# A two-block transformer kernel on one core: MLP first products 512 columns wide, and layer 1 with its queries ahead of its keys

## The chip, the cores and the metric

The kernel runs on one core of a Trainium2 chip. Its time is device time in microseconds (us) of one execution. The engines that matter are TensorE (PE: matmuls, with the weight loads as PEld beside them), VectorE (DVE), ScalarE (ACT), GpSimd (POOL) and SyncE (SP), which issues the weight loads as DMAs. The granted clock of TensorE stands in the profile as a share of full speed: 1.00 is 2.4 GHz, 0.5 is 1.2 GHz.

## The reference: six layers on 256 tokens

A first block of two layers works on 256 latent tokens `x` and 256 context tokens `ctx` (d = 1024): layer 0 mixes by pooling, layer 1 by attention with 8 query heads and 2 key/value heads. A second block of four layers works on `x` alone (differential, sparse, forgetting and again differential attention). Each layer ends in an MLP of hidden width 4096 with a squared relu, so there are six: MLP 0 on 512 tokens, MLP 1 to MLP 5 on 256. All of it is float32.

```python
def sq_relu_mlp(h, w_in, w_out):
    return jnp.square(jax.nn.relu(h @ w_in)) @ w_out

for i in range(DEPTH):                       # first block; mixer of layer 0: pool, of layer 1: attention
    h_lat = modulate(rms_norm(x, g_mix_pre[i]), sh1, sc1)
    h_ctx = modulate(rms_norm(ctx, g_mix_pre[i]), csh1, csc1)
    ...
    x = x + gt1 * rms_norm(y_lat, g_mix_post[i])
    m_lat = sq_relu_mlp(modulate(rms_norm(x, g_mlp_pre[i]), sh2, sc2), w_mlp_in[i], w_mlp_out[i])
    x = x + gt2 * rms_norm(m_lat, g_mlp_post[i])

# layer 1: q for x alone; k and v for x and ctx; rms_norm of each q and k head; rotary on x; softmax over 512 keys
q_l, k_l, v_l = qkv_project(h_lat, w_qkv, g_q, g_k)
q_c, k_c, v_c = qkv_project(h_ctx, w_qkv, g_q, g_k)
```

## The kernel before, in words

**Products.** Each large float32 product is three matmuls of rounded operands: a value is held as a high part (`hi`) and the rest (`lo`), and high by high, high by low and low by high are added in PSUM (`three`). All matmuls are issued by one helper, so they stand under one line (L475).

**Weights.** They come in chunks of 1 MB (128 x 2048 float32), in the order of a list (`plan`), on SP's queue into 5 raw slots; the load of chunk n + 5 starts when PE has used chunk n. ACT copies a chunk to its high part (`hi<-raw`, L1221), DVE subtracts that for the low part (`raw_split<-raw,hi`, L1807). Both are called by `split_to(n)`, from fixed places in each engine's program; there are 4 slots for split chunks.

**Order.** Each engine has a program of its own, written in the order in which it runs, and waits on semaphores for the others (`w.wait_ge(*at(...))`, raised by `.then_inc(*mark(...))`). PSUM has 8 banks of 128 x 512 float32; `freed[bank]` names the event that PE waits for before it writes a bank again.

**MLP 1 to 5** (`mlp`): the hidden width is done in quarters of 4 chunks. For a chunk, PE makes two 128-wide hidden tiles (j = 0, 1), each from 8 k-steps of three 256-column matmuls (`hidden_tile`), both into halves of one bank; four banks (4 to 7) take turns. ACT copies the bank through relu (L1327), DVE squares it (L1898), ACT copies the high part (L1329), DVE subtracts for the low part (L1900). The second products (`rows_product`, 512 columns) of a quarter follow the next quarter's first products. The relu copy frees the bank.

**MLP 0** has both token sets: in its last quarter each of 4 chunks is multiplied with x's and ctx's four token tiles before the next chunk, and the sums of all four tiles come to their end with the last chunk.

**Layer 1** (`layer1_attention`). The residual of MLP 0 and the next norm are the tails: squares on ACT (L1241), an inverse root on POOL (L2491, L2493), then DVE makes a diagonal matrix of the roots (`diag`, L1844), and PE turns the normed rows to columns by matmuls with it (`to_cols`, `psum<-diag,x_rows`). ACT and DVE split these columns (the blocks: L1279, L1286; L1854, L1861). Then key/value columns are projected for x, then for ctx, and the queries of x in two halves of 4 heads. Each half then goes through its head norm (8 squares on ACT, a root on POOL, 8 scales on ACT, L1475), the rotation on DVE (`rotate`, L2048 to L2055), and transposes on PE. Then comes the loop over 16 score units (8 heads x 2 token tiles), and the output product `attn1`.

Of the kernel before, what the change touches and what calls it, by code (L numbers as in the profile page):

```python
# [14 lines left out]
P = 128  # L15
# [156 lines left out]
def _build(nc, A, out, ctx):  # L172
# [99 lines left out]
    plan_half_k(A["w_qkv"][0], 1024, 1536)  # L272
    plan_half_k(A["w_qkv"][0], 0, 1024)
# [97 lines left out]
    slim_h, slim_l = hcols_split(SEQ)  # L371
    y0_rows = work[:, 8192:12288].rearrange("p (i d) -> p i d", i=4)
# [8 lines left out]
    COLS_BANK = {"mlp0.0": 4, "mlp0.1": 0, "attn1.0": 4, "attn1.1": 4, "mlp1": 4}  # L381
# [17 lines left out]
    p1_cols = scratch1.rearrange("p (i k n) -> p i k n", i=2, k=AT)  # L399
    units = HQ * TT  # L400
# [69 lines left out]
    def tensor_program(e, w):  # L470
# [123 lines left out]

        def mlp(key, cols_key):
            cols = (slim_h, slim_l)
# [87 lines left out]

        def layer0_mlp():
# [10 lines left out]
            for q in range(QUARTERS):  # L696
                for n in range(KT // 2):
# [10 lines left out]
                    if n < MLP0_HALVES[q]:  # L708
# [7 lines left out]
                        half_modulation(layer, m, ch)  # L716
                for ch in range(2):
# [19 lines left out]
        def project(tiles, first_bank, chunks, cols_key, signal, *key):  # L737
            for i in tiles:
                bank_wait(first_bank + i)
                for c, (_, parts) in enumerate(chunks):  # L740
                    for j in range(4):
                        w.wait_ge(*at("cols", cols_key, 2 * c + j // 2))
                        for m, (lhs, rhs) in enumerate(three([h[:, 4 * c + j, i * P:(i + 1) * P] for h in (wide_h, wide_l)], [h[:, j, :] for h in parts])):
                            step = mm(bank(first_bank + i), lhs, rhs, c == 0 and j == 0 and m == 0, c == 1 and j == 3 and m == 2)
                step.then_inc(*mark(signal, *key, i))

        def layer1_attention():
            chunks = []
            for n in range(2):
                to_cols(f"attn1.{n}", seqs[n], 4)  # L750
                if n == 0:
                    chunks = [take(), take()]
                project((2 * n, 2 * n + 1), 0, chunks, f"attn1.{n}", "kv1")
            for c, _ in chunks:
                ticks.also(("chunk_used", c), ("kv1", 3))
            for b in range(AT):
                freed[b] = ("k1_normed",)
            for c in range(2):
                chunks = [take(), take()]
                project(range(TT), 4 + 2 * c, chunks, "attn1.0", "q1", c)  # L760
                for n, _ in chunks:
                    ticks.also(("chunk_used", n), ("q1", c, 1))
                freed[4 + 2 * c] = freed[5 + 2 * c] = ("q1_normed", c)
            w.wait_ge(*at("k1_rotated"))
            w.wait_ge(*at("k1_ctx", AT - 1))
            for h in range(HKV):
                bank_wait(h)
                for t in range(AT):
                    step = e.transpose(bank(h)[:, t * P:(t + 1) * P], kv_rows[:, t, h * P:(h + 1) * P], ident[:, :])
                step.then_inc(*mark("k1_turned", h))  # L770
                freed[h] = ("k1_cols", h)

            def turn_queries(c):
                w.wait_ge(*at("q1_rotated", c))
                for b in (2 * c, 2 * c + 1):
                    bk = 6 + b % 2
# [7 lines left out]
            turn_queries(0)  # L784

            def scores(i):
                h, t, bk = i // TT, i % TT, i % 2
                if i == units // 4:
                    turn_queries(1)
# [31 lines left out]
            mod_rows("gate_rows", ("mlp1", 0), 1, 5, 1, 0, 4)  # L821
            freed[4] = freed[5] = ("gate_gain", "mlp1", 0)
# [348 lines left out]
        to_cols("mlp1", x_rows, 4)  # L1171
# [38 lines left out]
    def scalar_program(e, w):  # L1210
# [102 lines left out]
        def mlp(key, before):  # L1313
            w.wait_ge(*at(*before))
            c0 = chunk[0]
            for q in range(QUARTERS + 1):
                if q < QUARTERS:
                    hh, hl = hidden_parts(q)
                    for n in range(KT // 2):
                        c = take()  # L1320
                        bk = 4 + n % 4
# [1424 lines left out]
```

## Time and profile before

| | |
|---|---|
| time before, median of 3 runs | 2349.42 us (2347.34 to 2350.73) |
| the profiled execution: its time, and its span | 2359.48 us, 2357.7 us |
| mean granted clock of TensorE | 0.964 |
| PE, DVE, ACT, POOL busy, share of the span | 95 %, 57 %, 48 %, 6 % |

The profiled execution's own time is 0.4 % above the median. A matmul's end is modelled in the trace, so what tells the pitch of matmuls is the start of one against the start of the next. A row that ends in xN stands for N records.

### The profile page before, as it was taken

What the parts mean: (1) busy time and instruction counts of PE and PEld (TensorE: products, weight loads), DVE (VectorE), ACT (ScalarE), POOL (GpSimd) and SP (SyncE); (2) the same over time, 40 slices, a digit from 0 to 9 for tenths busy, and PEclk for the clock granted to TensorE, in tenths of its full rate; (3) what the DMA queues carried; (4) which work ended last, traced back from release to release, by engine and by line L of the source; (5) the groups of instructions that cost most, each with busy time, mean ns of one, the idle gap of its engine ahead of it and who ended that gap; (6) DMA issues with size and microseconds to landing.
All of it is one profiled execution on the core that took longest, in us unless ns stands there. A gap on an engine that the chain in (4) does not pass through costs nothing.

```text
span 2357.7 us, 30675 instructions
## 1 busy us (share of the span) xinstructions
PE 2231.2 (95%) x12808; PEld 1899.0 (81%) x12808; DVE 1347.9 (57%) x1892; ACT 1133.1 (48%) x1657; POOL 137.6 (6%) x250
## 2 busy tenths in 40 slices
PE   6789999997798999999999999999999999989998
PEld 4467777876668988889988878998878998879987
DVE  4765445354465554766556765555576555566554
ACT  6564434243554434454445455444555444545443
POOL 2100000001100000010011000002000000000000
PEclk9799999998899999989999899999999999979999
DMA  9754445251414556336556404565525554615553
GB/s 332 189 177 162 152 152 179 90 196 54 172 36 144 182 193 198 126 113 194 180 183 195 149 5 139 183 191 175 193 95 161 179 196 163 211 62 179 181 194 107
DMA packets 222243, 375.19 MB, mean 159 GB/s; under 512 B 6970, under 2 KB 144490, under 8 KB 221978
## 3 DMA queue, kind: packets, MB, share of 16 engines
q1 hardware_dynamic: 216218, 354.56, 46.0%
q0 software_dynamic: 5888, 18.67, 3.0%
q8 instruction: 101, 1.65, 0.3%
q14 instruction: 36, 0.29, 0.0%
HBM read 370.03 MB, written 3.15 MB: 158 GB/s over the span
## 4 chain that ended last, share of the span: by engine, by line
PE 61%; DVE 5%; ACT 3%; issue 1%; POOL 0%; DVEq 0%; POOLq 0%; ACTq 0%
PE psum L475 60%; DVE raw_split L1807 1%; DVE work L2148 1%; ACT work L1541 1%; PE psum L549 0%; ACT hi L1221 0%; ACT square_out L1541 0%; PE psum L1138 0%; ACT hcols_split L1301 0%; ACT square_out L1241 0%; ACT work L1731 0%; DVE work L2207 0%; DVE square_out L2148 0%; PE psum L916 0%; DVE work L2209 0%
## 5 line engine op out<-in xcount | busy, mean ns | idle before, releaser
L1807 DVE TENSOR_TENSOR raw_split<-raw,hi 128x2048 fp32r<-128x2048 f32 x336 | 764.6, 2290 | 470.5 <-ACT hi L1221 470.1
L1221 ACT ACTIVATE hi<-raw 128x2048 fp32r<-128x2048 f32 x336 | 636.5, 1912 | 392.7 <-PE psum L475 250.3
L475 PE MATMUL psum<-hcols_split,hi 128*128 128x256 f32 (+1 forms) x4128 | 812.3, 297 | 4.8 <-DVE hcols_split L1861 4.7
L475 PEld LDWEIGHTS psum<-hcols_split,hi 128*128 128x128 f32 x4128 | 661.9, 192 | 29.2 <-issue 5.1
L475 PE MATMUL psum<-hcols_split,raw_split 128*128 128x256 f32 (+1 forms) x2064 | 611.3, 296 | 0.0
L475 PE MATMUL psum<-hi,work_split 128*128 128x512 f32 x1856 | 577.3, 390 | 1.1 <-ACT mods L1256 1.1
L475 PEld LDWEIGHTS psum<-hi,work_split 128*128 128x128 f32 x1856 | 348.5, 188 | 73.6 <-ACT mods L1256 1.6
L475 PEld LDWEIGHTS psum<-hcols_split,raw_split 128*128 128x128 f32 x2064 | 395.5, 192 | 9.6
L475 PE MATMUL psum<-raw_split,work_split 128*128 128x512 f32 x928 | 361.2, 389 | 0.0
L475 PE MATMUL psum<-hi,hcols_split 128*128 128x512 f32 (+1 forms) x960 | 302.0, 392 | 21.2 <-DVE raw_split L1807 7.7
L475 PEld LDWEIGHTS psum<-hi,hcols_split 128*128 128x128 f32 x960 | 181.9, 192 | 63.7 <-issue 17.8
L475 PEld LDWEIGHTS psum<-raw_split,work_split 128*128 128x128 f32 x928 | 174.3, 188 | 35.4
L475 PE MATMUL psum<-work 64*128 64x256 f32 (+8 forms) x808 | 172.0, 378 | 24.4 <-ACT work L1577 11.1
L475 PE MATMUL psum<-raw_split,hcols_split 128*128 128x512 f32 (+1 forms) x480 | 186.0, 388 | 0.0
L475 PEld LDWEIGHTS psum<-work 128*128 128x128 f32 (+1 forms) x808 | 124.6, 222 | 53.3 <-ACT work L1577 18.2
L1327 ACT ACTIVATE work<-psum 128x512 f32<-128x512 f32 x80 | 47.4, 593 | 179.6 <-PE psum L475 179.6
L475 PEld LDWEIGHTS psum<-raw_split,hcols_split 128*128 128x128 f32 x480 | 92.3, 192 | 17.2
L1898 DVE TENSOR_TENSOR work<-work 128x512 f32<-128x512 f32 x80 | 55.1, 689 | 86.6 <-ACT work L1327 86.6
L1329 ACT ACTIVATE work_split<-work 128x512 fp32r<-128x512 f32 x80 | 50.6, 632 | 102.3 <-DVE work L1898 102.3
L475 PE MATMUL psum<-hi,cond 128*4 128x512 f32 x192 | 81.2, 423 | 16.3 <-DVE raw_split L1807 16.3
L1900 DVE TENSOR_TENSOR work_split<-work,work_split 128x512 fp32r<-128x512 f32 x80 | 55.4, 693 | 55.9 <-ACT work_split L1329 55.9
L2506 POOL TENSOR_TENSOR small<-small 128x1 f32<-128x1 f32 x28 | 9.0, 322 | 1242.2 <-ACT square_out L1241 1242.2
(301 smaller groups left out, 1610.9 us busy)
## 6 DMA issues: line engine op xcount, KB each, us to landing
raw<-in_mlp_w SPq DMA_DIRECT2D x128, 1024.0 KB, 5.4
raw<-in_w_ada SPq DMA_DIRECT2D x48, 1024.0 KB, 6.2
raw<-in_w_mlp_in SPq DMA_DIRECT2D x32, 1024.0 KB, 5.6
raw<-in_w_mlp_out SPq DMA_DIRECT2D x32, 1024.0 KB, 5.0
raw<-in_da_w_in SPq DMA_DIRECT2D x24, 1024.0 KB, 5.3
raw<-in_ple_gate_w SPq DMA_DIRECT2D x16, 1024.0 KB, 4.9
raw<-in_fox_w_in SPq DMA_DIRECT2D x12, 1024.0 KB, 5.5
raw<-in_nsa_w_in SPq DMA_DIRECT2D x10, 1024.0 KB, 5.4
```

Source lines behind the costliest of these rows:

```text
L475: return e.matmul(out_, lhs, rhs, start=start, stop=stop, skip_group_check=True)
L1221: act(hi[c % HI_SLOTS][:, :], raw[c % RAW_SLOTS][:, :], ACT.Copy).then_inc(*mark("chunk_hi", c))
L1327: act(full, bank(bk).rearrange("p (k n) -> p k n", k=2), ACT.Relu).then_inc(*mark("relu", key, q, n))
L1329: act(hh[:, both, :], full, ACT.Copy).then_inc(*mark("hid_hi", key, q, n))
L1541: step = act(blocks(e_out, t), blocks(e_out, t), ACT.Exp, bias=stats2[:, cols + t:cols + t + 1], scale=0.125, accum_out=stats2[:, 32 + col ...
L1807: e.tensor_tensor(twin(r), r, h.bitcast(F32), subtract).then_inc(*mark("chunk_lo", c))
L1898: e.tensor_tensor(full, full, full, mult).then_inc(*mark("hid_square", key, q, n))
L1900: e.tensor_tensor(hl[:, both, :], full, hh[:, both, :].bitcast(F32), subtract).then_inc(*mark("hid", key, q, n))
L2148: step = e.tensor_tensor_reduce(blocks(e_out, t), blocks(bank(bk), t), bias_block(h_bias, t), 1.0, -3e38, add, ALU.max, stats2[:, cols + t ...
L2506: e.tensor_tensor(ss, rms_parts[:, 2 * i:2 * i + 1], rms_parts[:, 2 * i + 1:2 * i + 2], ALU.add).then_inc(*mark("tail_sum", key, i))
```

## The change

Four parts.

1. **First products of MLP 1 to 5.** `side_by_side` takes the place of `hidden_tile`: the high weights meet the high and the low columns as one moving operand of 512 columns (two strips of 256 that lie 2048 elements apart, `slim_both`), into a whole bank; the low weights meet the high columns in 256 columns, into its first half. A bank holds one hidden tile, and a chunk takes two banks (4, 5 or 6, 7). The two halves are added afterwards: ACT copies the second halves, DVE adds the first halves from PSUM, and relu and square are one DVE operation. The bank is free after DVE's addition. The split of a chunk is moved from ahead of the relu copy to behind these steps.
2. **MLP 0's last quarter** goes by token pairs: x's two tiles through all 4 chunks, then ctx's. x's tails run beside the second pair.
3. **Layer 1** projects the queries of x first (both halves), then turns ctx, then projects keys and values, for x and for ctx. Banks, the POOL's roots and ACT's order follow; the second queries are turned ahead of the score loop, and the split of one chunk of the output weights is moved into it.
4. **The way into MLP 1**: square, root and diagonal tile by tile. Two of the four matmuls that lay out a gate by rows (`mods,sel_rows`) are moved from ahead of the product `attn1` to between the two tiles.

The diff, cut to what its steps are (the score loop's and POOL's lines left out but for the roots):

```diff
-    plan_half_k(A["w_qkv"][0], 1024, 1536)
-    plan_half_k(A["w_qkv"][0], 0, 1024)
+    for c in (0, 512, 1024):
+        plan_half_k(A["w_qkv"][0], c, c + 512)
...
+    slim_both = lambda k, ts: view(slim_h, k * SEQ + ts.start, [[KT * SEQ, 2], [1, ts.stop - ts.start]])
...
+        def side_by_side(bk, parts, ready, j):
+            for k in range(KT):
+                w.wait_ge(*at(*ready(k // 2)))
+                weights = [c[:, k, j * P:(j + 1) * P] for c in parts]
+                mm(bank(bk), weights[0], slim_both(k, slice(0, SEQ)), k == 0, k == KT - 1)
+                step = mm(bank(bk)[:, 0:SEQ], weights[1], slim_h[:, k, :], False, k == KT - 1)
+            return step
...
-                        bk = 4 + n % 4
-                        bank_wait(bk)
                         for j in range(2):
-                            step = hidden_tile(bank(bk)[:, j * SEQ:(j + 1) * SEQ], parts, cols, lambda b: ("cols", cols_key, b), j)
+                            bk = 4 + (2 * n + j) % 4
+                            bank_wait(bk)
+                            step = side_by_side(bk, parts, lambda b: ("cols", cols_key, b), j)
+                            freed[bk] = ("hid_sum", key, q, n)
                         step.then_inc(*mark("chunk_used", c))
-                        freed[bk] = ("relu", key, q, n)
...
+        def last_quarter():
+            q, taken = QUARTERS - 1, []
+            for pair in range(2):
+                for ch in range(2):
+                    for n in range(2):
+                        if pair == 0:
+                            taken.append(take())
+                        used, parts = taken[2 * ch + n]
+                        for i in (2 * pair, 2 * pair + 1):
+                            bk = 4 * pair + 2 * ch + i % 2
...
+                        if pair == 1:
+                            if n == 0:
+                                step.then_inc(*mark("chunk_used", used))
+                            else:
+                                ticks.also(("chunk_used", used), ("y0", q, ch, 3))
...
+            to_cols("attn1.0", x_rows, 0)
+            queries(0)
+            queries(1)
+            to_cols("attn1.1", ctx_rows, 0)
+            chunks = [take(), take()]
+            for n in range(2):
+                project((2 * n, 2 * n + 1), KV_BANK, chunks, f"attn1.{n}", "kv1")
+                if n == 0:
+                    turn_queries(0)
+                    turn_queries(1)
...
-            mod_rows("gate_rows", ("mlp1", 0), 1, 5, 1, 0, 4)
...
-        to_cols("mlp1", x_rows, 4)
+        for t in range(TT):
+            w.wait_ge(*at("diag", "mlp1", t))
+            for k in range(KT):
...
+            if t == 0:
+                mod_rows("gate_rows", ("mlp1", 0), 1, 5, 1, 0, 0)
...
@@ ACT, in mlp @@
-                        c = take()
+                        c = chunk[0]
-                        act(full, bank(bk).rearrange("p (k n) -> p k n", k=2), ACT.Relu).then_inc(*mark("relu", key, q, n))
+                        act(full, psum[:, 4 + 2 * (n % 2):6 + 2 * (n % 2), SEQ:2 * SEQ], ACT.Copy).then_inc(*mark("hid_part", key, q, n))
+                        split_to(c + AHEAD + 1)
+                        chunk[0] += 1
...
@@ DVE, in mlp @@
-                        take()
-                        w.wait_ge(*at("relu", key, q, n))
-                        e.tensor_tensor(full, full, full, mult).then_inc(*mark("hid_square", key, q, n))
+                        w.wait_ge(*at("hid_part", key, q, n))
+                        e.tensor_tensor(full, psum[:, 4 + 2 * (n % 2):6 + 2 * (n % 2), 0:SEQ], full, add).then_inc(*mark("hid_sum", key, q, n))
+                        w.wait_ge(*at("hid_sum", key, q, n))
+                        e.scalar_tensor_tensor(full, full, 0.0, full, ALU.max, mult).then_inc(*mark("hid_square", key, q, n))
+                        split_to(chunk[0] + AHEAD + 1)
+                        chunk[0] += 1
```

On PE, at MLP 1's first product (`hcols_split` are the columns, `hi` and `raw_split` the two parts of a weight chunk), the kernel before has:

```order
L475 MATMUL psum<-hcols_split,hi 128x256 [waits cols,cols_hi,chunk_lo]
L475 MATMUL psum<-hcols_split,hi 128x256
L475 MATMUL psum<-hcols_split,raw_split 128x256
L475 MATMUL psum<-hcols_split,hi 128x256 x2
L475 MATMUL psum<-hcols_split,raw_split 128x256
```

and the changed one:

```order
L478 MATMUL psum<-hcols_split,hi 128x512 [waits cols,cols_hi,chunk_lo]
L478 MATMUL psum<-hcols_split,raw_split 128x256
L478 MATMUL psum<-hcols_split,hi 128x512
L478 MATMUL psum<-hcols_split,raw_split 128x256
L478 MATMUL psum<-hcols_split,hi 128x512 [waits cols]
```

Two 256-column matmuls with the same weights have become one of 512 columns; the number of columns is the same.

On DVE, within an MLP and for one chunk, before (square, low part of the hidden values, split of a weight chunk):

```order
L1807 TENSOR_TENSOR raw_split<-raw,hi 128x2048 [waits chunk_hi]
L1898 TENSOR_TENSOR work<-work 128x512 [waits relu]
L1900 TENSOR_TENSOR work_split<-work,work_split 128x512 [waits hid_hi]
L1807 TENSOR_TENSOR raw_split<-raw,hi 128x2048 [waits chunk_hi]
L1898 TENSOR_TENSOR work<-work 128x512 [waits relu]
```

and now:

```order
L2003 TENSOR_TENSOR work<-psum,work 128x512 [waits hid_part]
L2005 SCALAR_TENSOR_TENSOR work<-work 128x512 [waits hid_sum]
L1913 TENSOR_TENSOR raw_split<-raw,hi 128x2048 [waits chunk_hi]
L2009 TENSOR_TENSOR work_split<-work,work_split 128x512 [waits hid_hi]
L2003 TENSOR_TENSOR work<-psum,work 128x512 [waits hid_part]
```

There is one more operation for each chunk, which reads PSUM, and the split of the weights stands between the square and the low part.

On ACT, in layer 1 between the projections, before (L1468 copies values, L1241 squares heads, L1475 scales them, L1221 splits weights):

```order
L1468 ACTIVATE work<-psum 128x256 [waits cols,tensor_projection]
L1468 ACTIVATE work<-psum 128x256 [waits tensor_projection] x3
L1241 ACTIVATE square_out,small<-psum 128x128 [waits tail_square]
L1241 ACTIVATE square_out,small<-psum 128x128 [waits scalar_layer1] x7
L1475 ACTIVATE work<-psum,small 128x128 [waits pool_root]
L1475 ACTIVATE work<-psum,small 128x128 x7
L1221 ACTIVATE hi<-raw 128x2048 [waits loaded4]
L1221 ACTIVATE hi<-raw 128x2048 [waits loaded0]
L1241 ACTIVATE square_out,small<-psum 128x128 [waits scalar_layer1,tensor_projection]
```

and now (L1273 splits weights, L1293 squares, L1536 scales, L1338 and L1331 are the blocks of ctx's columns):

```order
L1273 ACTIVATE hi<-raw 128x2048 [waits tensor_projection,loaded4]
L1273 ACTIVATE hi<-raw 128x2048 [waits loaded0]
L1293 ACTIVATE square_out,small<-psum 128x128 [waits cols_square]
L1293 ACTIVATE square_out,small<-psum 128x128 [waits scalar_layer1] x7
L1536 ACTIVATE work<-psum,small 128x128 [waits pool_root]
L1536 ACTIVATE work<-psum,small 128x128 x7
L1293 ACTIVATE square_out,small<-psum 128x128 [waits scalar_layer1,tensor_projection]
L1293 ACTIVATE square_out,small<-psum 128x128 [waits scalar_layer1] x7
L1338 ACTIVATE work<-psum,small 128x256 [waits cols_turned]
L1338 ACTIVATE work<-psum,small 128x256
L1338 ACTIVATE hcols_split<-psum,small 128x256 x2
```

The first heads that ACT squares and scales are now the queries', behind the split of the last two chunks of `w_qkv` (those of the keys and values), and ctx's blocks stand behind the second queries' squares.

## Rows read from the trace of the kernel before

**Rows 1.** The page, busy time of each engine, its share and instructions:

```profile
PE 2231.2 (95%) x12808; PEld 1899.0 (81%) x12808; DVE 1347.9 (57%) x1892; ACT 1133.1 (48%) x1657; POOL 137.6 (6%) x250
```

**Rows 2.** Busy time by stretches: four of layer 1, into MLP 1, one MLP:

```profile
core 0: us, PE busy (x) PEld busy (x) DVE busy (x) ACT busy (x) POOL busy (x), PEclk, DMA share, GB/s
...
557.20:572.90 15.70, 5.73 (x33) 5.19 (x33) 8.09 (x14) 6.77 (x16) 4.51 (x10) 0.67 0.20 67
...
584.20:592.70 8.50, 5.00 (x29) 4.56 (x29) 2.36 (x7) 4.20 (x9) 5.76 (x12) 0.80 0.34 121
592.70:620.60 27.90, 22.95 (x103) 18.35 (x101) 12.94 (x30) 15.76 (x52) 3.10 (x3) 0.96 0.43 148
...
634.00:644.20 10.20, 2.79 (x17) 2.18 (x15) 2.68 (x6) 7.28 (x28) 3.01 (x3) 0.74 0.89 291
...
713.30:727.00 13.70, 7.55 (x40) 6.97 (x39) 5.93 (x12) 7.98 (x17) 3.35 (x7) 0.75 0.49 153
1046.50:1227.10 180.60, 180.60 (x1160) 165.26 (x1160) 102.00 (x78) 86.67 (x83) 2.58 (x9) 1.00 0.57 184
```

**Rows 3.** Timeline of PE in that MLP's first products (start, length):

```profile
1163.97 0.40 PE L475 MATMUL psum<-hcols_split,hi 128*128 128x256 f32 x2
...
1164.33 0.40 PE L475 MATMUL psum<-hcols_split,hi 128*128 128x256 f32 x2
```

**Rows 4.** The same of its second products:

```profile
1140.43 0.62 PE L475 MATMUL psum<-hi,work_split 128*128 128x512 f32 x2
...
1141.11 0.62 PE L475 MATMUL psum<-hi,work_split 128*128 128x512 f32 x2
```

**Rows 5.** Groups by line in that MLP: busy, mean ns of one | idle before:

```profile
L1807 DVE TENSOR_TENSOR raw_split<-raw,hi 128x2048 fp32r<-128x2048 f32 x33 | 75.1, 2291 | 47.5 <-ACT hi L1221 47.5
...
L1221 ACT ACTIVATE hi<-raw 128x2048 fp32r<-128x2048 f32 x33 | 62.5, 1910 | 31.4 <-PE psum L475 17.6 <-DMA raw<-in_mlp_w 13.8
...
L1898 DVE TENSOR_TENSOR work<-work 128x512 f32<-128x512 f32 x16 | 11.0, 688 | 16.6 <-ACT work L1327 16.6
...
L1327 ACT ACTIVATE work<-psum 128x512 f32<-128x512 f32 x16 | 9.5, 592 | 33.1 <-PE psum L475 33.1
...
L1820 DVE TENSOR_TENSOR work<-psum,gains 128x512 f32<-128x512 f32 x3 | 2.1, 687 | 1.3 <-ACT square_out L1241 1.3
...
L1827 DVE SCALAR_TENSOR_TENSOR x_rows<-work,small,x_rows 128x512 f32<-128x512 f32 x2 | 1.4, 749 | 1.2 <-POOL small L2515 1.2
```

**Rows 6.** Timeline of PE, the first matmul of the key projection:

```profile
572.90 0.47 PE L475 MATMUL psum<-hi,hcols_split 128*128 128x512 f32 x1
```

**Rows 7.** Timeline of all engines, the second queries' way to the first scores:

```profile
634.05 0.28 ACT L1241 ACTIVATE square_out<-psum 128x128 f32<-128x128 f32 x1 [5.97 <-PE psum L475]
...
637.30 0.20 POOL L2491 TENSOR_SCALAR small<-small 128x8 f32<-128x8 f32 x1 [15.03 <-ACT square_out L1241]
...
639.25 2.17 ACT L1475 ACTIVATE work<-psum,small 128x128 f32<-128x128 f32 x8 [2.04 <-POOL small L2493]
...
641.46 0.76 DVE L2048 TENSOR_TENSOR work<-work 128x256 f32<-128x256 f32 x2 [8.21 <-ACT work L1475]
...
644.20 5.53 PE L475 MATMUL psum<-work 128*128 128x512 f32 x6 [0.69 <-ACT work L1497]
...
645.10 0.69 DVE L2055 TENSOR_TENSOR work<-work 128x512 f32<-128x512 f32 x1
```

**Rows 8.** Timeline of ACT, first and last row of ctx's blocks:

```profile
590.12 1.02 ACT L1286 ACTIVATE work<-psum,small 128x256 f32<-128x256 f32 x2 [2.97 <-PE psum L475]
...
594.95 0.64 ACT L1279 ACTIVATE hcols_split<-work 128x512 fp32r<-128x512 f32 x1
```

**Rows 9.** Timeline of PE, the gates' rows, and MLP 1's columns:

```profile
684.48 4.99 PE L475 MATMUL psum<-mods,sel_rows 5*128 5x512 f32 x8
...
719.35 5.95 PE L475 MATMUL psum<-diag,x_rows 128*128 128x128 f32 x30 [0.88 <-DVE diag L1844]
```

**Rows 10.** DMA issues of layer 1's first weights: KB each, us to landing:

```profile
raw<-in_w_qkv SPq DMA_DIRECT2D x6, 1024.0 KB, 5.1
```

More of the change, by code:

```diff
@@ L733, in layer0_mlp, with project @@
                             ticks.also(("chunk_used", used), ("y0", q, ch, 3))
-        def project(tiles, first_bank, chunks, cols_key, signal, *key):
+        def project(tiles, banks, chunks, cols_key, signal, *key):
             for i in tiles:
-                bank_wait(first_bank + i)
+                bk = banks[i]
+                bank_wait(bk)
                 for c, (_, parts) in enumerate(chunks):
@@ new lines, in turn_queries @@
+            def turn_queries(c):
+                w.wait_ge(*at("cols", "attn1.1", 3))
+                for b in (2 * c, 2 * c + 1):
+                    w.wait_ge(*at("q1_turned", b))
+                    act(q1_cols[:, 2 * b:2 * b + 2, :], bank(TURN_BANK[c] + b % 2).rearrange("p (h n) -> p h n", h=2), ACT.Copy).then_inc(*mark("q1_cols", b))
+            for i in range(4):
+                if i == 2:
+                    squares(0)
+                    split_to(n0 + 2)
+                    blocks(0)
+                    split_to(n0 + 3)
+                tail_squares("mlp0", i, y0_rows[:, i, :], lambda ch: ("y0_sum", QUARTERS - 1, ch, i))
@@ new lines, in layer1_attention @@
+            squares(1)
+            split_to(n0 + 5)
+            query_squares(0)
+            query_scales(0)
+            chunk[0] += 2
+            query_squares(1)
+            blocks(1)
+            query_scales(1)
+            chunk[0] += 2
+            for n in range(2):
+                tiles = (2 * n, 2 * n + 1)
+                of = [(t, h) for t in tiles for h in range(HKV)]
+                keys, ss = [bank(KV_BANK[t])[:, h * HD:(h + 1) * HD] for t, h in of], head_ss[:, 4 * n:4 * n + 4]
+                for t in tiles:
+                    w.wait_ge(*at("kv1", t))
+                head_squares(keys, ss, f"k1{n}")
+                if n == 0:
+                    values_rows(tiles)
+                head_scales(keys, [kv_rows[:, t, h * HD:(h + 1) * HD] for t, h in of], ss, f"k1{n}", ("k1_normed", n))
+                if n == 0:
+                    turn_queries(0)
+                    turn_queries(1)
+                    split_to(n0 + 6)
@@ L1996, in layer0_mixer, with sum_pair @@
             mod_to_cols(0, 3, mod_cols[:, 0, 2, :, :])
+        def sum_pair(pair, chs=(0, 1)):
+            q = QUARTERS - 1
+            for ch in chs:
+                for i in (2 * pair, 2 * pair + 1):
+                    seg = half(y0_rows[:, i, :], ch)
+                    w.wait_ge(*at("y0", q, ch, i))
+                    w.wait_ge(*at("y0_sum", q - 1, ch, i))
+                    e.tensor_tensor(seg, bank(4 * pair + 2 * ch + i % 2), seg, add).then_inc(*mark("y0_sum", q, ch, i))
         def layer0_mlp():
```

258 lines of the change are left out of this document (159 added, 99 removed).

## The prediction

> **What bounds the kernel now.** I read the page's busy times first, then stretches, then the timelines of the places that the change touches. The page has PE busy for 95 % of the span [rows 1], so the other engines cost only where PE stands waiting for them. The stretches [rows 2] show where that is. In a whole MLP (the last of its rows, 180.60 us) PE is busy for every microsecond at granted clock 1.00, so there only fewer or shorter matmuls can gain, while DVE (102.00) and ACT (86.67) have about half of the time free. In layer 1 PE stands: 15.70 − 5.73 = 10.0 us of the first row, 3.5 of the second, 4.9 of the third and 7.4 of the fourth, together 25.8, and on the way into MLP 1 6.1 of 13.70. In each of these rows the granted clock is below 1.00, so that what PE does there is slower too (a stretch at 0.5 is the 1.2 GHz level).
>
> **Part 1, the wide first products.** Consecutive triples of 256-column matmuls start 0.36 us apart [rows 3], 0.120 for each; triples of 512 columns 0.68 apart [rows 4], 0.227 each. So 256 more columns cost 0.107 us and a matmul has 0.013 beside its columns. A wide one and a narrow one make 0.227 + 0.120 = 0.347, against 0.360 for the three now. There are 5 MLPs x 16 chunks x 2 tiles x 8 k-steps = 1280 triples: 1280 x 0.0133 = **−17.1 us**. No row shows a moving operand in two strips; from below the bound is −17.1, from above 0 (the strips each pay what a matmul pays now), and I take −17.1, since within a strip the columns lie as in rows 3.
>
> The rule that speaks against this: the Trainium skill, "TensorE: Matmul & The Clock Gate", section "Back-to-back issue gap", gives a warm gap of N/2.4 + 2.5 ns, 109 and 216 ns for the two widths. By it a triple would go from 0.3275 to 0.325 us and the part would be worth −3.2 us. Rows 3 and 4 differ from it (120 and 227, hence 13 ns and not 2.5), and the measurement decides.
>
> The added work: for each chunk ACT still copies 128x512 from PSUM (0.59), DVE now adds from PSUM (0.69, as L1820), then squares in an operation like L1827 (0.75) where L1898 was (0.69) [rows 5]. From the end T of a chunk's products: copy to T+0.7, sum to 1.4, square to 2.2; DVE's split (2.29) to about 5.0, low part to 5.7. ACT's split (1.91) runs from 0.7 to 2.6. A chunk takes PE 16 x 0.347 = 5.55 us; DVE is busy 4.4 of it, ACT 3.1. A pair of banks is wanted again at T+5.55 and free at 1.4; the split chunk is wanted two chunks later, except at an MLP's start, where it is ready about 5.0 after the first chunk against 5.55. So the work is hidden by PE, and I cost it at 0; without that cover it would be the sum's lateness for every chunk, which a rival below prices.
>
> **Part 2, and part 3 up to the scores.** Let E = 557.2 be the end of MLP 0. The first row of layer 1 is the tails of x: PE stands 10.0 us and the key projection starts at 572.90 [rows 6], E+15.7. In the new order x's sums end half a quarter earlier, and the tails (squares, root, residual, diagonal, blocks of x: all of that first row, 15.70) fit into the 21.8 us in which PE multiplies ctx's pair. E itself I leave: the four chunks of the quarter are wanted within 21.8 us, one each 5.4, and a split is 2.29 on DVE [rows 5]. Then, from E: x's columns turned, 3.4 to 4.8 (the 32 records at 0.10 to 0.15; 5.95/30 = 0.20 stands in rows 9 at mostly half clock), both query halves 21.8 (2 x 48 matmuls of 0.227), ending about E+26; ctx's columns to 29.4. ACT must by then have split two chunks and scaled the first queries, since keys use those banks: the load is issued at +15.1 and lands 5.1 later [rows 10], the split ends at 22.2, 8 squares take 3.2, the root 2.0, the scales 2.2 (634.05 to 637.30, to 639.25, and the length of that row) [rows 7], to 29.8. So x's keys run from 29.9 to 40.8. Then PE waits for the second queries' rotation: their squares end at 33.0, ctx's blocks, 5.5 us [rows 8], at 38.6, scales at 40.8, the rotation (641.46 to 645.79 in rows 7, 4.35) at 45.2. PE stands for 4.4. ctx's keys follow from 46.3 to 57.2, and then a chain of key squares, root, scales, product with the gain, transposes and copies, 1.6 + 1.6 + 1.1 + 0.8 + 0.5 + 1.1 and 0.6 for the handovers: the first score at E+64.5. Before, it is at 644.20 [rows 7], E+87.0. In other words PE's idle time goes from 25.8 to 12.2, and the slow-clock share of its busy time, about 9, goes too: −22.5. I give back 2.0, because a wait like the one of 4.4 is followed by slow matmuls: the second row of rows 2 has clock 0.80 over 8.50 us, 3.4 us at half speed, 1.7 lost. **−20.5 us**, with bounds −11 (only the first row's wait and its slow clock gone) and −23.
>
> **Part 3, the loop.** The chunk split moved into the score loop costs ACT 1.91 and DVE 2.29 [rows 5] among work that goes round at a few us for a pair of units: **+2.5**, bounds 0 and +4.2. The second queries' transposes leave the loop, 0 to −1; I take 0.
>
> **Part 4.** The four `mods,sel_rows` matmuls take 4.99 us ahead of the output product [rows 9]; two go to a place where PE waits anyway: **−1.8** (bounds −0.9, and half of 4.99, −2.5). On the way into MLP 1 PE turns the columns of both tiles after the second tile's diagonal: 30 records at 719.35, 5.95 us. With a diagonal per tile 16 of the 32 remain behind it, 14 x 0.2 = 2.8 less: **−2.7**, bounds 0 and −4.4 (clock higher as well).
>
> **Sum.** −17.1 − 20.5 + 2.5 − 1.8 − 2.7 = −39.6. The profiled execution's own time of 2359.5 would become 2319.9; the median is 2349.42, 0.4 % below it, and becomes 2309.8. All bounds at their best give 2301, at their worst 2342.
>
> **The rivals.**
>
> *The fixed 0.013 us doesn't fall*, because each of two strips pays it. For it: no row has two strips; against it: rows 3 and 4 give the same 0.013 for two widths, so it goes by matmul and not by column. Part 1 is 0: 2327. Chance 0.06. *Only a little of it falls*: if 0.0025 of the 0.0133 goes with the matmul and the rest stays with the triple, part 1 is −1280 x 0.0025 = −3.2: 2324, chance 0.02, since the rows show the whole 0.013 twice. This is what the gap of the page named above would give.
>
> *ACT's queue slips in layer 1.* The first queries' squares stand behind the split of the keys' chunks; if a load comes late, squares, scales, banks and rotation all come late, by the same time. For it: two loads that share the queue take longer than one, and ctx's blocks stand ahead of the second scales; against it: PE has 21.8 us of query products as cover. It would take 10 of the 20.5: 2320. Chance 0.13.
>
> *The MLP's banks come late.* If the sum comes more than 4.2 us after the chunk's end (or the chunk two ahead isn't split in time) PE waits in each of 80 chunks; at 0.3 us each that is +24: 2334. For it: DVE does the previous chunk's low part and a 2.29 split ahead of a sum, all in one queue; against it: 4.4 busy of 5.55. Chance 0.09.
>
> *Slower: the two strips are read slower than one.* The wide matmul at 0.258 us instead of 0.227 loses as much as the whole rest wins (39.6/1280 = 0.031 more); from there the change is slower. If the second strip went at half rate, +0.107 x 1280 = +137: 2447. For it: nothing in the trace, but no such operand is in it either; against it: the strips are as contiguous as the 256 columns of rows 3. Chance 0.06.
>
> **How the numbers follow.** 0.2 % of the time, 4.7 us, is about what a measurement of this kernel can tell from no change. The forecast case has 0.64, with 2302 to 2319 its own range; 2310 is its middle. The range takes in these two and the queue's slip, and reaches from 2299 (both good bounds, and a little for the runs' spread) to 2329; left out are the bank wait, the slow strips and some of the tails of the forecast, 0.19. Faster is all but the slow strips and a part of the bank wait grown worse than 0.5 us for each chunk: 0.91; within 0.2 %: 0.03; slower: 0.06.
>
> **What the changed profile would show.** Part 1: a wide matmul's start to the next k-step's 0.347 us, MLP stretches of PE busy throughout at 1.00, and about 3.4 us less for each MLP. If instead the pitch is 0.36, the first rival holds; if PE's rows wait for DVE's sum, that of the banks; if the pitch is above 0.378, the last. Part 2: the first query matmul within 5 us after MLP 0's last, without the wait of 10. Part 3: scores starting 64 to 67 us after MLP 0's end; if they start past 74, ACT's queue has slipped, and the row that tells is where ACT's first query squares begin. Part 4: the first product of MLP 1 about 11 us after the last `attn1` matmul, and two records of `mods,sel_rows` between the diagonals. The forecast is wrong above all if the strips have a price, since that is paid 1280 times, and everything else once.

## The result and the profile after

The changed kernel takes 2316.56 us (median of 4 runs, 2313.39 to 2316.80), the kernel before 2350.07 in the 4 runs beside it. The ratio is 0.9843, 95 % interval 0.9822 to 0.9865: 33.5 us less by the medians. The forecast was 2310, 39.6 us less, in a range of 2299 to 2329.

The page after (busy time, share, instructions), against [rows 1]:

```profile
PE 2204.8 (95%) x11528; PEld 1816.6 (78%) x11528; DVE 1394.2 (60%) x1972; ACT 1126.1 (49%) x1657; POOL 140.6 (6%) x252
```

The stretches after, against [rows 2]; the columns are as there:

```profile
core 0: us, PE busy (x) PEld busy (x) DVE busy (x) ACT busy (x) POOL busy (x), PEclk, DMA share, GB/s
...
554.30:558.30 4.00, 3.76 (x34) 3.59 (x32) 2.55 (x5) 2.83 (x6) 0.00 (x0) 1.00 0.62 200
...
580.30:585.00 4.70, 3.75 (x34) 3.59 (x32) 0.61 (x5) 2.36 (x10) 3.33 (x4) 1.00 0.73 254
...
596.00:600.50 4.50, 1.84 (x17) 1.61 (x16) 3.46 (x7) 2.75 (x13) 1.79 (x2) 1.00 0.00 0
600.50:611.50 11.00, 11.00 (x51) 9.05 (x50) 4.89 (x9) 4.17 (x7) 0.00 (x0) 1.00 0.01 2
611.50:618.70 7.20, 1.75 (x10) 1.14 (x8) 0.76 (x2) 3.87 (x16) 2.40 (x3) 0.78 0.83 280
...
685.60:697.00 11.40, 7.37 (x42) 5.25 (x42) 7.08 (x13) 6.31 (x14) 2.06 (x6) 1.00 0.58 184
1015.90:1194.90 179.00, 179.00 (x905) 151.70 (x904) 111.68 (x94) 85.88 (x85) 2.58 (x9) 1.00 0.58 186
```

The wait of 10 us at layer 1's start has become 0.2. What is left there are two waits of PE, 2.7 us in the row from 596.00 (for the rotation of the second queries, with their transposes inside the row) and 5.5 in the row from 611.50 (for the keys' norm), and a shorter one, 0.95 in the row from 580.30 (for the scales of the first queries). In the MLP PE still has no idle time, with DVE now at 111.68 us, so the added work is hidden, as was forecast; from start to start of its matmuls the stretch takes 178.80 us, before 180.49: 1.7 us less, where 3.4 was forecast.

The timeline of PE in that MLP's first products, against [rows 3]: a wide matmul (512 columns) and a narrow one in turns.

```profile
1102.73 0.40 PE L478 MATMUL psum<-hcols_split,hi 128*128 128x512 f32 x1
1102.97 0.28 PE L478 MATMUL psum<-hcols_split,raw_split 128*128 128x256 f32 x1
1103.08 0.40 PE L478 MATMUL psum<-hcols_split,hi 128*128 128x512 f32 x1
...
1105.91 0.40 PE L478 MATMUL psum<-hcols_split,hi 128*128 128x512 f32 x1
```

From the first row to the last are nine pairs in 3.18 us: 0.3533 for a pair, not 0.3467 and not 0.360. From a wide one to the narrow one behind it are 0.24 us (1102.73 to 1102.97), where runs of wide ones have 0.227 from start to start [rows 4]. 1280 x (0.3600 − 0.3533) = 8.5 us.

The path through layer 1, in rows of PE's timeline after (first query matmul, x's keys, ctx's keys, first score, gate rows, output product, into MLP 1):

```profile
554.30 3.73 PE L478 MATMUL psum<-diag,x_rows 128*128 128x128 f32 x32
558.27 0.47 PE L478 MATMUL psum<-hi,hcols_split 128*128 128x512 f32 x1 [0.24 <-DVE hcols_split L1967]
...
584.96 0.47 PE L478 MATMUL psum<-hi,hcols_split 128*128 128x512 f32 x1 [0.95 <-ACT work L1536]
...
599.65 1.09 PE L803 MATMUL psum<-ident,work 128*128 128x128 f32 x8 [2.66 <-DVE work L2178]
600.50 0.48 PE L478 MATMUL psum<-hi,hcols_split 128*128 128x512 f32 x1
...
618.67 4.96 PE L478 MATMUL psum<-work 128*128 128x512 f32 x6 [0.84 <-ACT work L1593]
...
660.10 1.98 PE L478 MATMUL psum<-mods,sel_rows 5*128 5x512 f32 x4
662.01 0.53 PE L478 MATMUL psum<-hi,hcols_split 128*128 128x512 f32 x1
...
691.77 2.05 PE L478 MATMUL psum<-diag,x_rows 128*128 128x128 f32 x16 [0.35 <-DVE diag L2596]
...
695.33 0.47 PE L478 MATMUL psum<-hcols_split,hi 128*128 128x512 f32 x1 [1.50 <-DVE hcols_split L1967]
...
696.74 0.50 PE L478 MATMUL psum<-hcols_split,hi 128*128 128x512 f32 x1 [0.48 <-DVE hcols_split L1967]
```

MLP 0 ends at E = 554.3 here. The first query matmul is at E+4.0 (forecast 3.4 to 4.8; before, the key projection at E+15.7 [rows 6]), the first score at E+64.4 (walked: 64.5; before E+87.0 [rows 7]). The output product ends at E' = 685.6. MLP 1's first product starts at E'+9.7 (before at E'+11.8), and it runs without a further wait from E'+11.1; the forecast had "about 11". Before, E' is 713.25 and its last wait ends at E'+13.75:

```profile
727.00 0.50 PE L475 MATMUL psum<-hcols_split,hi 128*128 128x256 f32 x2 [0.98 <-DVE hcols_split L1861]
```

The two profiled executions differ by 43.0 us, 9.5 more than the medians. Part of it lies where nothing was changed: MLP 0's first matmul, which has the same 460 matmuls ahead of it, starts at 135.14 before and 132.39 after, and the same 382 matmuls in the sparse layer (the stretch from 1339.4 before, from 1308.8 after) take 81.7 and 77.2 us, at a granted clock of 0.87 and 0.96. The experiments come back to this.

### The profile page after: what moved, and what is told of

Same layout as the page of the kernel before. It is cut to its first block, busy times and chain, and to the rows that moved or that the text cites. A ratio compares the mean times of both kernels' runs of the same rounds, so it can differ in the third digit from the quotient of the medians.

```text
span 2314.7 us, 28199 instructions
## 1 busy us (share of the span) xinstructions
PE 2204.8 (95%) x11528; PEld 1816.6 (78%) x11528; DVE 1394.2 (60%) x1972; ACT 1126.1 (49%) x1657; POOL 140.6 (6%) x252
## 4 chain that ended last, share of the span: by engine, by line
PE 61%; DVE 5%; ACT 3%; issue 1%; POOL 0%; DVEq 0%; POOLq 0%; ACTq 0%
PE psum L478 60%; DVE raw_split L1913 1%; DVE work L2297 1%; ACT work L1636 1%; PE psum L552 0%; ACT square_out L1636 0%; ACT hi L1273 0%; ACT hcols_split L1353 0%; ACT work L1826 0%; ACT square_out L1293 0%; PE psum L957 0%; DVE square_out L2297 0%; DVE work L2356 0%; DVE square_out L2446 0%; PE psum L1179 0%
## 5 line engine op out<-in xcount | busy, mean ns | idle before, releaser
L478 PE MATMUL psum<-hcols_split,hi 128*128 128x512 f32 (+1 forms) x2848 | 804.2, 355 | 5.8 <-DVE hcols_split L1967 5.7
L1273 ACT ACTIVATE hi<-raw 128x2048 fp32r<-128x2048 f32 x336 | 638.4, 1914 | 350.6 <-PE psum L478 249.8
L478 PEld LDWEIGHTS psum<-hcols_split,hi 128*128 128x128 f32 x2848 | 503.9, 191 | 89.2 <-issue 6.8
L478 PEld LDWEIGHTS psum<-hi,work_split 128*128 128x128 f32 x1856 | 348.4, 188 | 74.3 <-ACT mods L1308 1.4
L478 PE MATMUL psum<-work 128*128 128x128 f32 (+8 forms) x808 | 165.8, 370 | 24.0 <-ACT work L1672 11.0
L2003 DVE TENSOR_TENSOR work<-psum,work 128x512 f32<-128x512 f32 x80 | 55.2, 690 | 175.5 <-ACT work L1378 175.4
L478 PE MATMUL psum<-raw_split,cond 128*4 128x512 f32 x192 | 80.1, 417 | 0.0
L1293 ACT ACTIVATE square_out<-psum 128x512 f32<-128x512 f32 (+1 forms) x72 | 35.3, 490 | 74.6 <-PE psum L478 73.9
```

Source lines behind the costliest of these rows:

```text
L478: return e.matmul(out_, lhs, rhs, start=start, stop=stop, skip_group_check=True)
L1273: act(hi[c % HI_SLOTS][:, :], raw[c % RAW_SLOTS][:, :], ACT.Copy).then_inc(*mark("chunk_hi", c))
L1293: act(square_out[:, 512 * halves[0]:512 * halves[0] + width], src, ACT.Square, accum_out=dst).then_inc(*mark(*event))
L2003: e.tensor_tensor(full, psum[:, 4 + 2 * (n % 2):6 + 2 * (n % 2), 0:SEQ], full, add).then_inc(*mark("hid_sum", key, q, n))
```

## The experiments

Two questions: why the wide products gave half, and which of the other parts gave what. Where a run has no ratio, its profile's stretches are what counts; an MLP's stretch (MLP 2 to 5, from the start of the six matmuls ahead of its first products to the start of its last second product) repeats to 0.03 us.

**One strip in place of two.** The columns are stored with high and low part of a k-step next to each other, so that the wide operand is 512 neighbouring columns.

```diff
-    slim_h, slim_l = hcols_split(SEQ)
-    slim_both = lambda k, ts: view(slim_h, k * SEQ + ts.start, [[KT * SEQ, 2], [1, ts.stop - ts.start]])
+    slim = hcols[:, 0:2 * KT * SEQ].rearrange("p (k s n) -> p s k n", s=2, k=KT)
+    slim_h, slim_l = twin(slim[:, 0]), twin(slim[:, 1])
+    slim_both = lambda k: view(slim_h, 2 * k * SEQ, [[1, 2 * SEQ]])
```

> The changed kernel with the high and low columns of a k-step stored next to each other, so that the wide matmul reads 512 neighbouring columns instead of two strips of 256. In the changed kernel a wide matmul starts 0.237 us before the narrow one behind it, a narrow one 0.118 before the next wide one, and an MLP takes 178.8 us. Theory A (the second strip costs about 0.010 us): wide 0.227, narrow 0.120, an MLP about 177.1 to 177.5 us, the whole about 8 us less than the changed kernel, near 2308. Theory B (what costs is that matmuls of two widths alternate) and theory C (the added PSUM reads of DVE slow PE): as the changed kernel, 0.237 and 178.8 us, near 2316.

Measured: MLPs of 178.80 us, 0.236 on average from a wide one's start to the narrow one behind it and 0.3533 for a pair, as in the changed kernel; ratio to before 0.9841 (0.9823 to 0.9859). Theory A falls: the second strip costs nothing that can be seen.

**Wide ones first, then narrow ones.**

```diff
             for k in range(KT):
                 w.wait_ge(*at(*ready(k // 2)))
-                weights = [c[:, k, j * P:(j + 1) * P] for c in parts]
-                mm(bank(bk), weights[0], slim_both(k, slice(0, SEQ)), k == 0, k == KT - 1)
-                step = mm(bank(bk)[:, 0:SEQ], weights[1], slim_h[:, k, :], False, k == KT - 1)
+                mm(bank(bk), parts[0][:, k, j * P:(j + 1) * P], slim_both(k, slice(0, SEQ)), k == 0, k == KT - 1)
+            for k in range(KT):
+                step = mm(bank(bk)[:, 0:SEQ], parts[1][:, k, j * P:(j + 1) * P], slim_h[:, k, :], False, k == KT - 1)
```

> The changed kernel with the 8 wide matmuls of a hidden tile first and then its 8 narrow ones; the strips stay. Theory A (strips): wide ones still 0.237 apart, narrow ones 0.118 to 0.120, an MLP 178.8 us. Theory B (alternating widths): 0.227 and 0.120, an MLP about 177.2 us. Theory C (DVE's PSUM reads): as theory A.

Measured: an MLP takes 177.70 us; the run 2311.84. PE's timeline:

```profile
1099.90 2.00 PE L478 MATMUL psum<-hcols_split,hi 128*128 128x512 f32 x8
1101.74 1.12 PE L478 MATMUL psum<-hcols_split,raw_split 128*128 128x256 f32 x8
1102.70 1.55 PE L478 MATMUL psum<-hcols_split,hi 128*128 128x512 f32 x6
```

Eight wide ones take 1.84 us, 0.230 each, and eight narrow ones 0.96, 0.120 each. 1.1 of the 1.7 us that an MLP lacked are back, with the strips, the columns and DVE's work as they were. So theory B holds in its direction (theories A and C foretold 178.8), but a run of eight is still dearer than 8 x 0.227 = 1.81. The single starts in the trace (the row above joins eight) show where: behind narrow ones the first five wide ones are spaced 0.233, 0.236, 0.228, 0.233 and 0.231, the sixth 0.227. The kernel before has the same where its second products begin behind 256-column ones:

```profile
1093.78 0.40 PE L475 MATMUL psum<-hi,work_split 128*128 128x512 f32 x1
1094.02 0.40 PE L475 MATMUL psum<-raw_split,work_split 128*128 128x512 f32 x1
...
1095.39 0.39 PE L475 MATMUL psum<-raw_split,work_split 128*128 128x512 f32 x1
```

Seven starts in 1.61 us, against 7 x 0.2267 = 1.587. With no change of width an MLP would take 180.49 − 256 x 0.0133 = 177.08; the 32 returns to wide ones cost 0.62 us, 0.019 each. That the weights alternate between `hi` and `raw_split` isn't what costs: in the kernel before they alternate too, and at one width the pitch is steady ([rows 3], [rows 4]). Why a return to 512 columns costs anything was not tried and stays open.

**The same by chunk:** the 16 wide matmuls of both tiles of a chunk, then its 16 narrow ones, which tests that price.

```diff
                         for j in range(2):
-                            bk = 4 + (2 * n + j) % 4
-                            bank_wait(bk)
-                            step = side_by_side(bk, parts, lambda b: ("cols", cols_key, b), j)
-                            freed[bk] = ("hid_sum", key, q, n)
+                            bank_wait(banks[j])
+                            wide_part(banks[j], parts, lambda b: ("cols", cols_key, b), j)
+                        for j in range(2):
+                            step = narrow_part(banks[j], parts, j)
+                            freed[banks[j]] = ("hid_sum", key, q, n)
```

> The changed kernel with the 16 wide matmuls of a chunk (both tiles) first and then its 16 narrow ones. Theory (each run of wide matmuls behind narrow ones costs about 0.019 us net, as the 32 such places of an MLP in the run with 8 and 8 show: 177.70 against 180.49 - 3.41 = 177.08): half as many places, 0.3 us less, an MLP at 177.4 us. Rival (the rest of the loss belongs to the strips or to DVE's reads): 177.7 us.

PE's timeline of one chunk:

```profile
1101.94 3.82 PE L478 MATMUL psum<-hcols_split,hi 128*128 128x512 f32 x16
1105.59 2.08 PE L478 MATMUL psum<-hcols_split,raw_split 128*128 128x256 f32 x16
1107.51 0.40 PE L478 MATMUL psum<-hi,work_split 128*128 128x512 f32 x1
```

Measured: MLPs of 177.40 us (four of them within 0.02). 16 returns cost 0.32 us, 0.020 each: the theory's number, and the rival falls. Going from 32 returns to 16 took 0.30 us, so none would leave 177.10, next to the 177.08 worked out above. The run as a whole took 2317.41, no less than the changed kernel; where that may lie, is told below.

**The wide products alone, and all but them.** The first is the kernel before with `side_by_side` and its steps on ACT and DVE; the second is the changed kernel with the old ones (its edit on PE is shown; ACT and DVE have their old steps too).

```diff
-                            step = side_by_side(bk, parts, lambda b: ("cols", cols_key, b), j)
+                            step = hidden_tile(bank(bk)[:, j * SEQ:(j + 1) * SEQ], parts, cols, lambda b: ("cols", cols_key, b), j)
```

> The kernel before with the wide first products of MLP 1 to 5 alone. The part is worth what an MLP's stretch shows: 180.5 to 178.8 us, five times, -8.6 us, so near 2341 if the median of before is 2349.5. Rival: the added work of ACT and DVE costs something outside of the products (at MLP starts or ends), and less than 6 us are left.

> The changed kernel with the first products of MLP 1 to 5 as before: the parts in MLP 0, layer 1 and the way into MLP 1 alone. The stretches of the two traces give -26.6 us for them (-22.7 to the first score, +1.1 in the loop, -3.3 to the end of the output product, -1.7 into MLP 1), near 2323. Rival: a part of that was the clock's chance in the profiled run of before, and the runs show -18 to -22.

Measured: the products alone 2343.34 against 2351.83, ratio 0.9964 (0.9951 to 0.9977), −8.5 us (5.4 to 11.5 less), with MLPs of 178.80 and the last wait on the way into MLP 1 ending at E'+13.75 as before; everything else alone 2327.91, ratio 0.9894 (0.9875 to 0.9913), −23.9, with MLPs of 180.49. Together −32.4, where the whole shows −33.5: the parts add up. The first is the theory's number, though the rival's "less than 6" lies just inside the interval. For the second the interval (20.5 to 29.4 us less) holds the 26.6 of the stretches and the upper end of the rival's 18 to 22, so the times don't tell these two apart.

**MLP 0's last quarter by chunk again**, the new order of layer 1 kept:

```diff
-            for pair in range(2):
-                for ch in range(2):
-                    for n in range(2):
+            for ch in range(2):
+                for n in range(2):
+                    for pair in range(2):
```

> The changed kernel with MLP 0's last quarter in the old order (each chunk times all four tiles), the new order of layer 1 kept. Theory: the token pairs are what hides x's tails; without them x's last sums come about 2.7 us ahead of MLP 0's end instead of 21.8, so PE waits 9 to 12 us again before the first query matmul (E+13 to E+16 instead of E+3.96), and the first score comes 9 to 11 us later than E+64.4. Rival: the new order of layer 1 hides most of it by itself, since later waits shrink: the first score at most 4 us later.

```profile
556.50 0.39 PE L478 MATMUL psum<-hi,work_split 128*128 128x512 f32 x1
558.10 0.46 PE L478 MATMUL psum<-diag,x_rows 128*128 128x128 f32 x2 [1.22 <-DVE diag L1950]
559.74 5.25 PE L478 MATMUL psum<-diag,x_rows 128*128 128x128 f32 x30 [1.18 <-DVE diag L1950]
568.83 0.77 PE L478 MATMUL psum<-hi,hcols_split 128*128 128x512 f32 x1 [3.84 <-DVE hcols_split L1967]
```

The first query matmul is at E+12.1 (E = 556.7), the first score at E+74.7: 10.3 us later than with the pairs, as the theory has it. On the way it missed: PE stood for 1.22 + 1.18 + 3.84 = 6.2 us and not for 9 to 12, and the first query matmul came 8.1 us later, not 9 to 12. The other 2.2 us are lost behind it, where PE is busy throughout at a lower clock:

```profile
core 0: us, PE busy (x) PEld busy (x) DVE busy (x) ACT busy (x) POOL busy (x), PEclk, DMA share, GB/s
556.70:568.90 12.20, 5.96 (x34) 5.45 (x33) 9.71 (x13) 9.14 (x11) 4.92 (x9) 0.78 0.52 140
568.90:592.00 23.10, 23.10 (x92) 18.87 (x93) 17.59 (x22) 14.90 (x34) 7.44 (x10) 0.89 0.25 92
```

So with the new order of layer 1 in place the token pairs are worth 10.3 of the 22.7 us up to the first score, and the new order without them the other 12.4; the pairs with the old order were not run. The run took 2326.63.

**The queries' transposes behind both pairs of key tiles**, on PE and on ACT:

```diff
-                if n == 0:
+                if n == 1:
                     turn_queries(0)
                     turn_queries(1)
```

> The changed kernel with the transposes of the queries behind the second pair of key tiles instead of between the two pairs. In the changed kernel PE stands about 4.5 us between the pairs for the second queries' rotation and 7.2 us before the first score. Theory: the first wait is on the path, the second starts earlier and takes the transposes in: first score at E+60 to E+61 instead of E+64.4, about -4 us. Rival: ACT's four copies of the turned queries (0.6 us each) now stand ahead of the last keys' scales, and half of it is given back: E+62 to E+63.

```profile
core 0: us, PE busy (x) PEld busy (x) DVE busy (x) ACT busy (x) POOL busy (x), PEclk, DMA share, GB/s
...
596.00:608.00 12.00, 12.00 (x55) 9.88 (x54) 8.99 (x17) 5.30 (x17) 1.79 (x2) 1.00 0.01 1
```

Measured: the second pair of key tiles follows the first without a gap, and the first score is at 615.53, E+60.2, 4.2 us earlier. The theory holds, the rival falls; the run took 2310.53.

**Gate rows ahead of the product again:**

```diff
             freed[6] = freed[7] = ("gate_gain", "attn1", 0)
+            mod_rows("gate_rows", ("mlp1", 0), 1, 5, 1, 0, 4)
+            freed[4] = freed[5] = ("gate_gain", "mlp1", 0)
             rows_product((slim_h, slim_l), KT, "attn1", lambda n: ("o1_lo", HQ - 1))
```

> The changed kernel with the two matmuls of MLP 1's gate rows back ahead of the output product of layer 1. From the changed kernel's last score work to the product 1.91 us (before: 4.92). Theory A: four records at 0.43 us, 1.7 us, is the part's worth, and the product starts 3.6 us after the first gate record. Theory B: what went from 4.92 to 1.91 holds a fall of the clock that comes with it: 4.9 us, at a granted clock under 0.8 there. The way into MLP 1 becomes shorter by nothing, since PE waits there for the second tile.

```profile
662.67 3.79 PE L478 MATMUL psum<-mods,sel_rows 5*128 5x512 f32 x8
666.39 0.80 PE L478 MATMUL psum<-hi,hcols_split 128*128 128x512 f32 x1
```

Eight records take 3.72 us up to the product, against 1.91 for four: the part is worth 1.8 (theory A). The 4.92 of before [rows 9] had 1.2 more in it, at a mean clock of 0.66 in the 10 us from 684.4; the kernel with the wide products alone has the same 4.92. So from before to after this stretch became 3.0 us shorter, 1.8 for the moved rows and 1.2 with the clock, which none of the runs with the new order of layer 1 has there. The way into MLP 1 did not become shorter (first product at E'+9.73 against 9.72), so the two matmuls cost nothing where they now stand.

**The second output chunk split behind the score loop:**

```diff
-                if i == units // 2:
-                    split_to(n0 + 7)
```

> The changed kernel without the split of the second output weight chunk inside the score loop; it is done behind the loop. Theory: the split costs the loop 1 to 2.5 us (first score to first gate record 41.4 us, becomes 39 to 40.4) and is hidden behind the first chunk's product. Rival: the loop gains nothing (its period is set by another chain), or PE waits in the output product for the late chunk and the gain is given back: the product takes more than 23.6 us.

Measured: the loop takes 39.42 us instead of 41.43, and the output product 21.90 with PE busy all the time (21.87 in a second profile of the changed kernel; the 23.6 of the first has a clock of 0.76 in its first 7 us). The split in the loop costs 2.0 us, and behind it nothing. Without it the loop is 0.9 shorter than before (40.28); that this is the second queries' transposes, which left the loop, was not tried. The run took 2315.47.

**Three of these together**, and the changed kernel again beside it:

> The changed kernel with three edits at once: wide and narrow matmuls grouped by chunk, the transposes of the queries behind both pairs of key tiles, and the second output weight chunk split behind the score loop. Theory: they add up, 5 x 1.4 + 4.2 + 2.0 = 13.2 us less than the changed kernel, near 2303 to 2305, 0.981 of before becomes about 0.980. Rival: they overlap or bring back slow-clock stretches, and less than 8 us are left.

> The changed kernel itself, as it is, beside the one above. It repeats: ratio to before 0.984 to 0.986.

Measured: 2310.36 us (4 runs, 2309.02 to 2312.91), ratio 0.9826 (0.9812 to 0.9840), and 2315.12 for the changed kernel, ratio 0.9837 (0.9824 to 0.9851). Each edit shows its gain in its stretch (first score at E+59.95, the loop 39.43, MLPs 177.40: 4.4, 2.0 and 1.4 for each of them), some 13 us, but the runs differ by 4.8 only, and the two intervals overlap. The theory's sum is not what the runs show; the rival, less than 8 us left and slow-clock stretches, is. Where the profiled run lost it, is in stretches with the same instructions. First the combined kernel's sparse layer, then that of the changed kernel's repeat:

```profile
1303.00:1385.00 82.00, 74.46 (x384) 59.07 (x383) 49.98 (x266) 46.73 (x171) 0.80 (x1) 0.88 0.05 17
```

```profile
1307.50:1382.00 74.50, 65.64 (x384) 52.12 (x383) 48.12 (x266) 46.46 (x170) 0.80 (x1) 1.00 0.06 19
```

The same 382 matmuls take 81.6 and 74.3 us, at clock 0.88 and 1.00. The run by chunk had 81.7 there as well. In the 13 profiles at hand this stretch takes 74.3 to 83.5 us, and the 460 matmuls ahead of MLP 0 take 122.5 to 127.4. The combined kernel also had slow stretches in the output product (23.5 us against 21.9) and in MLP 1's first products.

It is not the profiled run alone. All four runs of the combined kernel have a mean granted clock of 0.971 and the run by chunk has 0.972, while the nine runs of the changed kernel have 0.974 to 0.977, the run with the late transposes 0.976 and the one with the split behind the loop 0.975 (one run each). An estimate from these: 0.005 of 2311 us is 11.6 us of PE's full speed at most, enough for the 13.4 − 4.8 = 8.6 that are missing. So, of the three edits, the grouping by chunk is the one that goes along with the lower clock, and in these runs it loses about what it gains in the MLPs. That it brings the fall about isn't shown: the grouping by eight had 0.975 and 76.0 us in the sparse layer, and there the kernel before had 81.7 and the changed kernel with the old products, which groups nothing, 83.5. Why the clock falls in one run of this layer and not in another was not tried and stays open.

## Why the prediction was right, and where it wasn't

The direction and the range held, and the time of the forecast was 6.6 us too low. The range says little for part 1, since it also holds the 2327 of the rival in which that part is worth nothing. By its own steps:

**Part 1** (−17.1 forecast) was mis-sized by half: −8.5 alone in runs, 1.7 in the stretch of each of MLP 2 to 5. The step that failed is "a wide one and a narrow one make 0.227 + 0.120": both numbers were read in long runs of one width, and the new order alternates widths. Each return from narrow to wide costs up to 0.02 us over the next five matmuls, and in strict alternation 0.0067 for each pair. The bound from above (0, if each strip pays) kept the case inside the bounds by luck: the strips cost nothing, and what does cost was not among the rivals. Grouped by chunk (5 x 3.1 = 15.5 us less in the MLPs) it comes close to the whole 0.0133 that rows 3 and 4 gave. By the gap in the Trainium skill, "TensorE: Matmul & The Clock Gate", section "Back-to-back issue gap", it would have been an estimated −3.2, which the measured −8.5 is not either; that section calls this gap the one of an isolated matmul and puts a stream of 512-column matmuls at 131 ns, where [rows 4] show 227.

**The evacuation** at no cost: right. PE is busy for 179.00 of 179.00 us in the MLP, with DVE 9.7 us busier. The rival of the late banks did not occur.

**Parts 2 and 3 up to the score** (−20.5): the walk gave E+64.5 and −22.5, the trace E+64.4 and −22.7. In between, x's keys waited for the first queries' scales and started at E+30.7 and not 29.9; the wait for the second rotation took that up, and ctx's keys started at 46.2 (walked: 46.3). What was wrong is the 2.0 given back for the clock: through the wait of the second rotation and behind it (the rows from 596.00 and 600.50) the granted clock stayed at 1.00. It fell in the next, longer wait (0.78 in the row from 611.50), where the kernel before had it too (0.74 in the row from 634.00 in [rows 2]). Of the slip of ACT's queue, priced at 10, no more than that 0.8 is seen.

**The loop** (+2.5): the split costs 2.0, by taking it out, but from before to after the loop is only 1.1 longer (40.3 and 41.4 us): the 0 to −1 that the forecast took as 0 may be the other 0.9. **Gate rows** (−1.8): 1.8 by undoing them, 3.0 from before to after. **Into MLP 1** (−2.7): the last wait ends at E'+11.1 instead of 13.75, −2.6; in the profiled run up to 1.7 of it went again, since MLP 1's first 7 us ran at a mean clock of 0.76 (0.98 in the repeat). That per-tile diagonals do this was read from the stretch, not tried by undoing them.

**The sum** from before to after, by stretches, is −8.5 − 22.7 + 1.1 − 3.0 − 2.6 = −35.7. The runs gave −33.5, by the interval 31.7 to 41.8 us less. So against the forecast of −39.6 the products are 8.6 us short, while the stretch up to the score (2.2, the 2.0 held back for the clock among them), the loop (1.4) and the gate rows (1.2) came out better than forecast. That these go the other way, so that the total is nearer to the forecast than part 1 is, is luck.

## What to carry to other kernels

The pitch of a matmul read in a run of equal ones holds for runs of equal ones: where a change mixes widths, look for a place in the trace where the width changes, and count the starts there; then group equal widths as far as banks allow, and look at the total too: by chunk that gained 1.4 us in each MLP here, and the run was no shorter. A walk through a stage, with its durations mostly from rows, was good to 0.1 us over 64 at its end (0.8 on the way), and the two waits that it left in the new order showed where the next 4 us lay. Gains of a few us are better read from their stretch than from the total, as long as stretches with the same instructions differ by 9 us from profile to profile; but a loss that comes back in every run, as the combined kernel's 0.971, has to be counted, and only the total shows it.

## What the hardware showed that was not expected

- Behind 256-column matmuls the first five of 512 columns are spaced 0.228 to 0.236 us instead of 0.227; in strict alternation a pair takes 0.3533 instead of 0.3467. A moving operand in two strips of 256 columns, 2048 elements apart, is read as fast as one of 512.
- A wait of PE is not always followed by slow matmuls: behind the 2.7 us in the changed kernel's row from 596.00 the clock stayed at 1.00, where the kernel before has 0.80 in a row with 3.5 us of waiting (from 584.20 in [rows 2]). With the same 382 matmuls the sparse layer ran at 0.87, 0.88, 0.96 or 1.00, and its time differs by up to 9 us.
- The mean granted clock of a kernel repeats closely from run to run (0.971 in all four runs of the combined kernel, 0.974 to 0.977 in nine of the changed one), so a difference of some 0.005 between two kernels is worth looking for.
